# Decoder step: each FFN in two halves of its inner width, and gate/up pairs as seven block products in place of eight

## The edit

- Each FFN runs as first half of the up projection (11 turns), first half of the down projection added to the stream, second half up, second half down. The hidden values kept are 11 chunks, not 22. The down projection makes two chunks of output in a turn.
- The first turns of each FFN (6 in the first FFN, 4 in each other) stay as they were. The other 70 pairs of gate and up are computed as a 2x2 block product by seven products: of weight quarters (128x512) and four sums of them, with halves of x and four differences of them. One product is 4 blocks x 3 parts of 272 columns, so a pair has 84 matmuls.
- For each such pair VectorE makes four sums of weight quarters, seven low parts and five additions of products; ScalarE makes seven high parts. Weights come as four loads of a quarter each.
- The differences of x are made once for each FFN, while the plain turns run.
- In the attention, the products of a sample's cached values run in three groups of three in the turns of heads 2 to 4 of each tile, not spread over six heads.

The core of the diff: the stages first, then the loads, the products of TensorE, and the work of ScalarE and VectorE for one pair and at the two starts.

```diff
-STAGES = [("up0", 22, 8), ("down0", 8, 11), ("pin", 4, 8), ("pgrp", 1, 8), ("pout", 4, 8),
-          ("up1", 22, 8), ("down1", 8, 11), ("up2", 22, 8), ("down2", 8, 11),
-          ("q", 6, 8), ("kv", 12, 8), ("wo", 4, 4), ("up3", 22, 8), ("down3", 8, 11)]
-RES = ("down0", "pout", "down1", "down2", "wo", "down3")
-PAIRS = ("pout", "wo")
-NORMED = ("pin", "up1", "up2", "q", "up3")
+STAGES = [("up0a", 11, 8), ("down0a", 4, 11), ("up0b", 11, 8), ("down0b", 4, 11),
+          ("pin", 4, 8), ("pgrp", 1, 8), ("pout", 4, 8),
+          ("up1a", 11, 8), ("down1a", 4, 11), ("up1b", 11, 8), ("down1b", 4, 11),
+          ("up2a", 11, 8), ("down2a", 4, 11), ("up2b", 11, 8), ("down2b", 4, 11),
+          ("q", 6, 8), ("kv", 12, 8), ("wo", 4, 4),
+          ("up3a", 11, 8), ("down3a", 4, 11), ("up3b", 11, 8), ("down3b", 4, 11)]
+RES = ("down0b", "pout", "down1b", "down2b", "wo", "down3b")
+NORMED = ("pin", "up1a", "up2a", "q", "up3a")
+
+
+PLAIN = {"up0a": 6, "up1a": 4, "up2a": 4, "up3a": 4, "up0b": 0, "up1b": 0, "up2b": 0, "up3b": 0}
...
+            def stream_seven(stage, i):
+                y = SEVEN[stage] + i - PLAIN[stage]
+                first = isinstance(i, int) and i == PLAIN[stage]
+                w = w13[int(stage[2])]
+                for q in (0, 2, 1, 3):
+                    s, h = q // 2, q % 2
+                    if first:
+                        sp.wait_ge(lo_made[s], USED[stage] + PLAIN[stage])
+                    elif h == 0:
+                        sp.wait_ge(w_sum_made, 4 * y - 1)
+                        if q == 0:
+                            sp.wait_ge(seven_lo_made, 7 * y - 6)
+                    else:
+                        sp.wait_ge(seven_lo_made, 7 * y - 2 + s)
+                    col = FF * s + (KH * P if stage[3] == "b" else 0)
+                    sp.dma_start(raw[s][:, 4 * h:4 * h + 4, :], w[:, 4 * h:4 * h + 4, bass.ds(col + i * P, P)]) \
+                        .then_inc(quarter_in[q], 16)
...
+            def product(y, n, out, a, at, cols, start=True, a_lo=None):
+
+                pe.wait_ge(seven_lo_made, 7 * y + n + 1)
+                hi, lo = seven_hi[n], seven_lo[n]
+                for k in range(4):
+                    own = a[:, at + k, cols], a_lo[:, at + k, cols]
+                    for j, (w, b) in enumerate(((hi, own[0]), (hi, own[1]), (lo, own[0]))):
+                        m = nc.tensor.matmul(out[:, 0:HALF], w[:, k, :], b, start=start and k == 0 and j == 0,
+                                             stop=k == 3 and j == 2, skip_group_check=not start)
+                m.then_inc(seven_done, 1)
+
+            def pair(stage, i, odd):
+                y = SEVEN[stage] + i - PLAIN[stage]
+                f = int(stage[2])
+                first = isinstance(i, int) and i == PLAIN[stage]
+                second_pair = isinstance(i, int) and i == PLAIN[stage] + 1
+                gate, up_b = pa[:, odd, :], pb[:, odd, :]
+                a_half, b_half, every = slice(0, HALF), slice(HALF, T), slice(0, HALF)
+                if first and stage[3] == "a":
+                    pe.wait_ge(gate_silu, GATED[stage] + PLAIN[stage])
+                    pe.wait_ge(h_made, HIDDEN[stage] + PLAIN[stage])
+                    if f == 0:
+                        pe.wait_ge(sb_evac, 1)
+                        pe.wait_ge(sbn_ok, 1)
+                elif first:
+                    pe.wait_ge(part_made, DC * (f + 1))
+                elif not second_pair:
+                    pe.wait_ge(seven_silu, 2 * y - 3)
+                product(y, 0, gate, xhi, 0, a_half, a_lo=xlo)
+                if first:
+                    pe.wait_ge(t_ready, 4 * f + 4)
+                else:
+                    pe.wait_ge(c_made, 5 * y - 4)
+                product(y, 1, pc[:, 0, :], t_hi[1], 0, every, a_lo=t_lo[1])
+                if not first and not second_pair:
+                    pe.wait_ge(c_made, 5 * y - 5)
+                product(y, 2, up_b, t_hi[0], 0, every, a_lo=t_lo[0])
+                if not first:
+                    pe.wait_ge(c_made, 5 * y - 3)
+                product(y, 3, pc[:, 1, :], t_hi[2], 0, every, a_lo=t_lo[2])
+                pe.wait_ge(p1_copied, y + 1)
+                product(y, 4, gate, xhi, 4, a_half, start=False, a_lo=xlo)
+                if not first:
+                    pe.wait_ge(c_made, 5 * y - 1)
+                product(y, 5, pd[:, 0, :], t_hi[3], 0, every, a_lo=t_lo[3])
+                pe.wait_ge(c_made, 5 * y + 3)
+                product(y, 6, up_b, xhi, 4, b_half, start=False, a_lo=xlo)
...
+                def each(k):
+                    if k == 0:
+                        pe.wait_ge(seven_silu, 2 * SEVEN[stage] - 1)
+                        pe.wait_ge(h_lo_made, hidden - 1)
+                    if k == KH - 1:
+                        pe.wait_ge(h_lo_made, hidden)
+
+                def evac(s, i):
+                    if stage[5] == "a":
+                        pe.wait_ge(part_made, DC * f + 2 * i - 1 + s)
+                    else:
+                        pe.wait_ge(res_made, RBASE[stage] + 2 * i - 1 + s)
+
+                linear(stage, lambda k: hhi[:, k, :], lambda k: hlo[:, k, :], evac, each=each)
...
+            def seven_high(n, y, stage=None):
+                if n in (0, 4, 5):
+                    q = (0, None, None, None, 1, 3)[n]
+                    act.wait_ge(quarter_in[q], 16 * (y + 1))
+                    src = raw[q // 2][:, 4 * (q % 2):4 * (q % 2) + 4, :]
+                else:
+                    m = (None, 1, 0, 2, None, None, 3)[n]
+                    act.wait_ge(w_sum_made, 4 * y + m + 1)
+                    src = w_sum[m][:]
+                if not (isinstance(y, int) and y == 0):
+                    act.wait_ge(seven_done, 7 * y - 6 + n)
+                if stage and n:
+                    act.wait_ge(w_used[0 if n < 3 else 1], USED[stage] + PLAIN[stage])
+                nc.scalar.activation(seven_hi[n][:], src, ACT.Copy).then_inc(seven_hi_made, 1)
+
+            def silu_seven(y, odd, half):
+                if half == 0:
+                    act.wait_ge(seven_done, 7 * y + 5)
+                    src = pa[:, odd, 0:HALF]
+                else:
+                    act.wait_ge(c_made, 5 * y + 5)
+                    src = c12[:]
+                nc.scalar.activation(sg[:, hcols(half)], src, ACT.Silu).then_inc(seven_silu, 1)
+
+            def pair(stage, i, odd):
+                y = SEVEN[stage] + i - PLAIN[stage]
+                first = isinstance(i, int) and i == PLAIN[stage]
+                last = isinstance(i, int) and i == UNITS[stage] - 1
+                seven_high(6, y, stage if first else None)
+                if not first:
+                    silu_seven(y - 1, 1 - odd, 1)
+                if not last:
+                    seven_high(0, y + 1)
+                act.wait_ge(seven_done, 7 * y + 1)
+                nc.scalar.activation(p1[:], pa[:, odd, 0:HALF], ACT.Copy).then_inc(p1_copied, 1)
+                if not first:
+                    hidden_hi(stage, i - 1)
+                if not last:
+                    for n in (1, 2, 3):
+                        seven_high(n, y + 1)
+                silu_seven(y, odd, 0)
+                if not last:
+                    seven_high(4, y + 1)
+                    seven_high(5, y + 1)
+                    return
+                round_hi(AFTER[stage], 0, 0)
+                silu_seven(y, odd, 1)
+                round_hi(AFTER[stage], 1, 0)
+                hidden_hi(stage, i)
...
+            def x_diff(f, n):
+                halfx = lambda c, j: x[:, c:c + 4, hcols(j)]
+                given = (halfx(0, 1), halfx(4, 1), halfx(4, 1), halfx(4, 0))[n]
+                taken = (halfx(0, 0), t_x[0][:], halfx(0, 1), t_x[1][:])[n]
+                if n in (1, 3):
+                    dve.wait_ge(t_made, 4 * f + (1 if n == 1 else 3))
+                out = t_x[n][:]
+                if f == 0 or n == 0:
+                    nc.vector.tensor_tensor(out, given, taken, ALU.subtract).then_inc(t_made, 1)
+                    return
+                k = NORMED.index(f"up{f}a")
+                for c in range(4):
+                    shift = diff_b[:, k, c:c + 1] if n == 2 else par[:, PB + k * DC + 4 + c:PB + k * DC + 5 + c]
+                    m = nc.vector.scalar_tensor_tensor(out=out[:, c, :], in0=given[:, c, :], scalar=shift,
+                                                       in1=taken[:, c, :], op0=ALU.add, op1=ALU.subtract)
+                m.then_inc(t_made, 1)
+
+            def x_diff_lo(f, m):
+                t = (1, 0, 2, 3)[m]
+                dve.wait_ge(t_hi_made, 4 * f + m + 1)
+                nc.vector.tensor_tensor(t_lo[t][:], t_x[t][:], t_hi[t][:].bitcast(F32), ALU.subtract) \
+                    .then_inc(t_ready, 1)
...
+            def w_sums(y, m):
+                if m == 0:
+                    dve.wait_ge(quarter_in[2], 16 * (y + 1))
+                    dve.wait_ge(quarter_in[3], 16 * (y + 1))
```

(257 more changed lines are left out.)

486 lines of the change are left out of this document (249 added, 237 removed).

## The program it belongs to

```python
def swiglu(x, w13, w2):
    gate, up = jnp.split(x @ w13, 2, axis=-1)
    return (jax.nn.silu(gate) * up) @ w2
...
        x = layer_norm(ALPHA * x + 0.5 * swiglu(x, ffn_w13[layer, 0], ffn_w2[layer, 0]), ln_g[layer, 0], ln_b[layer, 0])
...
        x = layer_norm(ALPHA * x + mix, ln_g[layer, 1], ln_b[layer, 1])
        x = layer_norm(ALPHA * x + 0.5 * swiglu(x, ffn_w13[layer, 1], ffn_w2[layer, 1]), ln_g[layer, 2], ln_b[layer, 2])
```

## The kernel as it stood

| what | value |
|---|---|
| time, median of 3 | 2324.59 us (2322.32 to 2328.8) |
| profiled execution, its own time | 2325.67 us |
| its span | 2323.9 us |
| mean granted TensorE clock | 0.969 |
| PE / DVE / ACT / POOL busy | 2213.8 / 931.5 / 679.7 / 249.3 us |
| chain that ended last, PE | 84% |
| idle of PE in line 666, all releasers | 10.7 us |
| weight loads of FFN, gate and up | x176, 512.0 KB each |

### One profiled run, no edit

The page is one execution under the profiler, slowest core; times in us unless marked ns, Lnnn a source line. Parts: engine busy times, 40 slices in busy tenths (PEclk is TensorE's granted clock), DMA queues, the critical chain, the costliest instruction groups (busy, mean ns, idle before and its releaser), DMA issues.

```text
span 2323.9 us, 42264 instructions
## 1 busy us (share of the span) xinstructions
PE 2213.8 (95%) x17383; PEld 2134.7 (92%) x17383; DVE 931.5 (40%) x1328; ACT 679.7 (29%) x1011; POOL 249.3 (11%) x256
## 2 busy tenths in 40 slices
PE   7999999979999999999999999999878889999998
PEld 7999999978999999999999999989745579999997
DVE  3233322685533332443333243377344363333324
ACT  3222222442422221242222224222222343222213
POOL 0000012104000002200000220210010040000122
PEclk9999999989999999999999999999878889999998
DMA  4233332212232333234333324676653322232331
GB/s 133 83 122 117 103 100 83 73 55 72 82 90 81 90 97 93 69 104 132 100 88 96 87 74 159 195 236 215 208 180 106 108 73 77 86 90 86 94 91 59
DMA packets 379214, 249.19 MB, mean 107 GB/s; under 512 B 8182, under 2 KB 360798, under 8 KB 379086
## 3 DMA queue, kind: packets, MB, share of 16 engines
q1 hardware_dynamic: 369031, 209.99, 30.5%
q0 software_dynamic: 10096, 37.94, 4.6%
HBM read 230.63 MB, written 22.35 MB: 109 GB/s over the span
## 4 chain that ended last, share of the span: by engine, by line
PE 84%; DVE 5%; DMA 5%; issue 2%; ACT 2%; SPq 1%; POOL 1%; POOLq 0%; ACTq 0%; DVEq 0%
PE pair L666 69%; PE pair L701 3%; DMA t_w_raw<-in_attn_w_kv 3%; PE pair L838 3%; PE pair L1112 2%; DMA t_cached_v<-in_cache_kv_w 1%; PE pair L1029 1%; PE pair L678 1%; PE pair L1135 1%; DVE t_u_sum L1823 1%; ACT t_w_hi L1233 1%; DVE t_w_lo L1592 1%; PE pair L1145 1%; DVE t_stream L1741 1%; DVE t_work L1733 0%
## 5 line engine op out<-in xcount | busy, mean ns | idle before, releaser
L1592 DVE TENSOR_TENSOR t_w_lo<-t_w_raw,t_w_hi 128x1024 fp32r<-128x1024 f32 (+2 forms) x292 | 407.1, 1394 | 711.1 <-ACT t_w_hi L1233 711.1
L666 PE MATMUL pair<-t_x_hi,t_w_hi 128*128 128x272 f32 x2816 | 587.1, 290 | 10.7 <-DVE t_w_lo L1592 6.1
L666 PE MATMUL pair<-t_x_lo,t_w_hi 128*128 128x272 f32 x2816 | 583.0, 288 | 0.0
L666 PE MATMUL pair<-t_x_hi,t_w_lo 128*128 128x272 f32 x2816 | 582.3, 288 | 0.0
L1233 ACT ACTIVATE t_w_hi<-t_w_raw 128x1024 fp32r<-128x1024 f32 (+2 forms) x292 | 325.1, 1115 | 826.1 <-PE pair L666 789.2
L666 PEld LDWEIGHTS pair<-t_x_hi,t_w_hi 128*128 128x128 f32 x2816 | 441.7, 189 | 11.8 <-DVE t_w_lo L1592 6.3
L666 PEld LDWEIGHTS pair<-t_x_lo,t_w_hi 128*128 128x128 f32 x2816 | 446.4, 189 | 0.0
L666 PEld LDWEIGHTS pair<-t_x_hi,t_w_lo 128*128 128x128 f32 x2816 | 441.9, 189 | 0.0
L666 PE MATMUL pair<-t_h_hi,t_w_hi 128*128 128x272 f32 x1232 | 255.7, 289 | 0.0
L666 PE MATMUL pair<-t_h_lo,t_w_hi 128*128 128x272 f32 x1232 | 254.0, 287 | 0.0
L666 PE MATMUL pair<-t_h_hi,t_w_lo 128*128 128x272 f32 x1232 | 253.7, 287 | 0.0
(11 more groups left out here) (254 smaller groups left out, 2627.8 us busy)
## 6 DMA issues: line engine op xcount, KB each, us to landing
t_w_raw<-in_ffn_w SPq DMA_DIRECT2D x176, 512.0 KB, 3.8
t_w_raw<-in_ffn_w SPq DMA_DIRECT2D x64, 704.0 KB, 4.5
t_cached<-in_cache_kv_w POOLq DMA_DIRECT2D x16, 1024.0 KB, 8.6
t_cached_v<-in_cache_kv_w POOLq DMA_DIRECT2D x16, 1024.0 KB, 10.9
t_w_raw<-in_attn_w_kv SPq DMA_DIRECT2D x24, 512.0 KB, 7.1
t_w_raw<-in_attn_w_q SPq DMA_DIRECT2D x12, 512.0 KB, 3.8
scratch_bias_rows<-scratch_bias_row SPq DMA_DIRECT2D x12, 384.0 KB
t_w_raw<-in_pool_w_in SPq DMA_DIRECT2D x8, 512.0 KB, 3.9
```

The source lines that it names most:

```text
L666: m = nc.tensor.matmul(out[:, j, 0:HALF], w[:, at + k, :], a(k)[:, j * HALF:(j + 1) * HALF], start=first and k == 0 and n == 0, stop=last ...
L1592: nc.vector.tensor_tensor(wlo[s][:, 0:k, :], raw[s][:, 0:k, :], whi[s][:, 0:k, :].bitcast(F32), ALU.subtract).then_inc(lo_made[s], 1)
```

## Measured

New time over old: 0.9968, so close to no change.

The changed kernel takes 2317.43 us (median of 20 runs, 2308.48 to 2327.07) against 2325.43 us before (20 runs). The ratio is 0.9968 with a 95% interval of 0.9954 to 0.9981: 0.32% faster, where about 1.5% was forecast.

A forecast was written before the change was run, and what follows sets the result against it. TensorE bounds the up turns before; afterwards VectorE's queue plus a load wait does. 2324.6 - 42 (pairs) + 11 (hand-overs) = 2294 us; predicted 2290 us, 8 in 10 between 2230 and 2350, chance of faster 0.72.

The forecast's parts named there:

- The price of a matmul: Up turns before the change: 480 matmuls in 60 us of busy TensorE, so 0.125 us each and 12.0 us a pair of 96.
- The count of 88 pairs: Up turns of the FFNs: three groups of 2816 matmuls were taken to make the 88 pairs.
- VectorE's queue as the new bound: Changed pairs: 10.1 us of VectorE operations plus a 1.2 us load wait turn the loop in about 11.4 us, not TensorE's 10.5.
- The load of a quarter at 3.1 to 3.3 us: Weight loads in the changed pairs: a quarter lands after 3.1 to 3.3 us, estimated from 3.8 us for 512 KB.
- The saving of 42 us in the pairs: The 70 changed pairs: each saves 0.6 us, 42 us in all.
- each FFN gains four new hand-overs at about 0.7 us, 11 us back: Between plain turns, pairs and down turns: four new hand-overs per FFN cost TensorE about 0.7 us each, 11 us altogether.
- the gathered cached values I put at nothing: Attention: grouping the products of the samples' cached values was expected to change the time by nothing.
- The strongest way to the other side: Changed pairs: dependent VectorE waits and slower loads add 1.3 us, loop 12.7 us, kernel about 2385 us; slower given 0.19.

## Afterwards

### Why the prediction was right in its loop and wrong in its sum

The main cause of the outcome: the seven-product form makes TensorE's work shorter, but the FFNs as a whole get nothing from it. About 38 us saved in the pairs are given back, and 3 more, at the seams between pairs, plain turns and down turns. What makes the kernel 8 us faster is the attention, where the products of the cached values were put in three groups: 13 us. With the attention's order put back and the FFN change kept, the kernel took 2329.5 us, 0.22% more than before (interval 0.06 to 0.38). With the attention's order alone and the FFNs untouched it took 2314.0 us, 0.56% less. The forecast was 2290 us in a range of 2230 to 2350. The time of 2317.4 lies in it, but the gain was put at about 35 us and was 8. (The terms of the sum give 2294; no term stands for the other 4 us.) That the kernel is faster at all, as forecast, is luck: the part that was to bring the gain came out slower, and a part put at nothing brought it.

- The price of a matmul (0.125 us) and of an old pair (12.0 us): right. TensorE was idle for less than 1 us in each of the old FFNs. The count of 88 pairs is right too, but by luck: the three groups of 2816 matmuls that it was read from hold 576 of the pooling and attention projections, and 576 of the FFNs stand on another line.
- VectorE's queue as the new bound, with a wait of 1.2 us for the last weight quarter and a loop of 11.4 us: right. The loop turned in 11.44 us and the wait was 1.1 to 1.2 us. With one operation of 0.63 us moved into that wait, the loop turned in 10.84 us and the kernel took 2286.3 us. The mechanism and its size both held: 31 us were gained, where the shorter loop by itself gives 62 x 0.58 = 36.
- The load of a quarter at 3.1 to 3.3 us, guessed from 3.8 for twice the bytes: 3.1. The Trainium skill, "DMA: Bandwidth & Descriptors", section "Anatomy of one DMA", puts a load at about 2.0 us plus its bytes over 436 GB/s, fitted for loads issued from GpSimd. As an estimate that gives 2.6 and 3.2 us; the trace has 3.1 and 3.8 for these loads of SyncE, 0.5 and 0.6 us above, and agrees that halving a load far from halves its time.
- The saving of 42 us in the pairs: nearly right. The intervals between neighbouring pairs average 11.51 us, so 70 x (12.05 - 11.51) = 38 us.
- The step "each FFN gains four new hand-overs at about 0.7 us, 11 us back" failed. The FFNs gave back 38 + 3 = 41 us. Four terms, read from the trace, make 37 of them:
  - The hand-overs that were counted cost 16.4 us in place of 11: eight of 1.14 us from pairs to down turns, four of 1.0 from plain turns to pairs, four of 0.82 from down turns to pairs.
  - The differences of x, made once for each FFN, were not counted at all. They fill ScalarE (4.1 us of rounding) just where it also adds the norm's shift (2.65 us), and TensorE stands 3.2 us in each of three FFNs, 9.5 us in all.
  - The clock was not counted either. Behind each of these three stalls TensorE's granted clock was 1.2 GHz for 3.4 to 6.8 us, with matmuls 0.227 us apart in place of 0.125: 5.8 us in all. Before the change it was 2.4 GHz all through these FFNs. With ScalarE's additions put one turn later the stalls were 1.0 us, the clock behind them stayed at 2.4 GHz, and the kernel took 2307.2 us, 10 us less than the changed kernel, where 6.6 of waiting and 5.8 of clock make 12. So this run shows the two terms together, not each alone.
  - Each down projection now ends with two chunks in halves, whose sums for the norm TensorE makes itself in full float32. These are 48 matmul records more in the kernel, 24 of them inside the four FFN stretches, at 0.23 us each (two start 0.46 us after the two before them): 5.5 us. No run tried this term.

  Of the other 4 us, some 3 are hidden in the idle rows, as an estimate: a matmul's record lasts 0.29 us while its neighbours start 0.125 apart, so each of the 19 waits costs 0.16 us more than its row says. The last 1 us is not pinned to a row.
- The step "the gathered cached values I put at nothing" failed too, and it hid the first error. It was judged by the work, which is the same. What it moves is the moment when a buffer comes free. Before, TensorE waited at the first head of the second, third and fourth tile: 12.8 us in two waits for loads of cached values, and 4.6 in one to which the profile gives no releaser. After, the load for the second tile is issued 7.7 us earlier and its data are needed two heads later, and all three waits are gone. The row of 12.8 us stood in the list of TensorE's waits before.
- The strongest way to the other side that was named, a loop of 12.7 us, did not come about. The FFNs came out slower all the same, through the seams, not through the loop.

### What to carry to other kernels

When arithmetic is taken from a saturated engine, sum what the helpers do for one turn with start-to-start times, and look in the order of their queues for a wait on a load that was issued late; one independent operation moved into such a wait was worth 31 us here. Count the seams by naming the operations that every engine has queued there, once-only preparations too, not by a flat price. And judge a reordering of equal work by when it frees a buffer and when the next data are needed: where two short lines of a large change touch that, they can carry the whole result.

### What the runs showed of the hardware

- VectorE's durations overlap: 512 columns show 0.69 us but start 0.60 apart, and 272 columns 0.43 and 0.35 (0.47 where the next operation reads the result). The Trainium skill, "VectorE: DVE Perf Modes", section "The TRN2 errata", gives (N+151)/0.96 ns for a float32 tensor_tensor, 691 ns at 512; the trace agrees for the single duration (682 to 688 ns). The queue runs 0.08 to 0.09 us an operation faster than durations added up, where no result is waited for. Over the nineteen operations of a pair the durations and waits add up to 12.6 us, and the loop turns in 11.4.
- TensorE's granted clock could fall at a single stall inside a busy stretch. In the changed kernel the three stalls of 3.18 us before the last plain turn were each followed by 1.2 GHz for 3.4 to 6.8 us, which cost 5.8 us beside the 9.5 us of the stalls; with 1.0 us in their place there was no fall. The waits of about 0.7 us in nearly every pair of the second to fourth FFN were followed by none, and the FFN stretches stand at 0.99 to 1.00 of 2.4 GHz on the whole. The length of the stall alone does not tell it: in the kernel with ScalarE's additions later, one wait of 3.5 us in the fourth FFN was not followed by a fall, and one of 1.7 us in the first FFN was.
- The products of a tile's cached values could start about 16 us after the first issue of its loads, though the median of one 1024 KB load is 10.9 us: six loads, four of them of 1024 KB, are issued within 4.1 us.
